# Second attention layer: weights divided early, values stationary, gate by channels

### What is the reference?

```python
def sink_softmax(sc, sink):
    m = jnp.maximum(jnp.max(sc, axis=-1, keepdims=True), sink)
    e = jnp.exp(sc - m)
    return e / (jnp.sum(e, axis=-1, keepdims=True) + jnp.exp(sink - m))

def swa_layer(x, norm_g, w_in, w_out, sinks, k_sh, v_sh, cos, sin):
    B, L, _ = x.shape
    q, gate = jnp.split(rms_norm(x, norm_g) @ w_in, 2, axis=-1)
    q = partial_rope(q.reshape(B, L, B_Q_HEADS, B_HEAD_DIM), cos, sin)
    o = swa_sink_attention(q, k_sh, v_sh, sinks)
    return x + (o * jax.nn.silu(gate)) @ w_out
```

### What was edited?

The exponentials are multiplied by the reciprocal of their sum before they are turned. The values become the stationary operand and the turned weights move, four heads in two halves of the output partitions, so the product comes out with channels on the partitions. The gate's units hold a block of 128 channels of the weights stationary and move 256 tokens (two channel blocks in each PSUM bank), so the gate has channels on the partitions too. The product of both is then used as it stands.

```diff
@@ scalar engine, step t
-                if t - 4 in O_TURN_AT:
-                    j = O_TURN_AT.index(t - 4)
-                    act.wait_ge(sem("ob_turned"), j + 1)
-                    for tok in range(2):
-                        cp = act.activation(obh[:, 4 * j:4 * j + 4, tok * P:tok * P + P],
-                                            ps[:, 5 + tok, :].rearrange("p (k q) -> p k q", q=P), ACT.Copy, scale=0.5)
-                    cp.then_inc(sem("obh_ready"), 1)
+                if t % 8 == 6 and t > 40:
+                    j = t // 8 - 5
+                    act.wait_ge(sem("gb_prod"), j + 1)
+                    act.activation(obh[:, 4 * j:4 * j + 4, :], gb2[:, :, :].rearrange("p b (c q) -> p (b c) q", q=T),
+                                   ACT.Copy, scale=0.5).then_inc(sem("obh_ready"), 1)
@@ vector engine, quad
-                    if n:
-                        dve.wait_ge(sem("b_o"), n)
                     own6(dve.reciprocal(st[:, 148:152], st[:, 144:148]))
+                    nk = (144, L)[n // 2 % 2]
+                    dve.tensor_tensor(eb_[:, :, 0:nk], eb_[:, :, 0:nk],
+                                      st[:, 148:152].unsqueeze(2).broadcast_to([P, 4, nk]), ALU.mult)\
+                       .then_inc(sem("b_norm"), 1)
                 for n in quads(t, 7):
                     j, tok, half = n // 4, n // 2 % 2, n % 2
                     dve.wait_ge(sem("b_pv"), n + 1)
-                    dve.tensor_tensor(ob[:, j, tok, half * 256:half * 256 + 256].rearrange("p (i d) -> p i d", d=BH),
-                                      ps[:, 2, 0:256].rearrange("p (i d) -> p i d", d=BH),
-                                      st[:, 148:152].unsqueeze(2).broadcast_to([P, 4, BH]), ALU.mult)\
-                       .then_inc(sem("b_o"), 1)
+                    k = 4 * j + 2 * half
+                    dve.tensor_copy(ob[:, k:k + 2, tok * P:tok * P + P],
+                                    ps[:, 2, 0:256].rearrange("p (k q) -> p k q", q=P)).then_inc(sem("b_o"), 1)
@@ vector engine, gate
             def gb(j):
 
+                if j:
+                    dve.wait_ge(sem("obh_ready"), j)
...
             def gb_times(j):
                 dve.wait_ge(sem("pair_read"), j * 2 + 10)
-                dve.tensor_tensor(gb2[:, :, :], gb2[:, :, :], ob[:, j, :, :], ALU.mult).then_inc(sem("gb_prod"), 1)
+                dve.wait_ge(sem("b_o"), 4 * j + 4)
+                y = gb2[:, :, :].rearrange("p b (c q) -> p (b c) q", q=T)
+                dve.tensor_tensor(y, y, ob[:, 4 * j:4 * j + 4, :], ALU.mult).then_inc(sem("gb_prod"), 1)
@@ tensor engine, quad
-                    pe.wait_ge(sem("b_exp"), n * 4 + 4)
+                    pe.wait_ge(sem("b_norm"), n + 1)
...
                     pe.wait_ge(sem("b_wt"), n + 1)
-                    for i in range(4):
-                        for kb in range(2 + tok):
-                            w = BLK[kb][1]
-                            mm = pe.matmul(ps[:, 2, i * BH:i * BH + BH], wtb[0:w, kb, i, :],
-                                           vb[0:w, kb, j * BH:j * BH + BH], start=kb == 0, stop=kb == 1 + tok)
+                    for kb in range(2 + tok):
+                        w = BLK[kb][1]
+                        for e in range(2):
+                            mm = pe.matmul(ps[e * BH:e * BH + BH, 2, 0:256], vb[0:w, kb, j * BH:j * BH + BH],
+                                           wtb[0:w, kb, e:4:2, :], start=kb == 0, stop=kb == 1 + tok)
                     mm.then_inc(sem("b_pv"), 1)
...
-                    if t > O_TURN_AT[0]:
-                        pe.wait_ge(sem("obl_ready"), len([x for x in O_TURN_AT if x < t]))
@@ tensor engine, gate
+            def gate_unit(t):
+
+                chunk, r = t // 8, t % 8
+                pe.wait_ge(lo_ready, units_before(G_B) + (t + 1))
+                for c in range(4):
+                    if r == 0 and c % 2 == 0:
+                        pe.wait_ge(sem("pair_read"), chunk * 2 + c // 2 - 1)
+                    y = ps[:, c // 2, c % 2 * T:c % 2 * T + T]
+                    for i in range(2):
+                        ws = [w[:, r % 4, i, c * P:c * P + P] for w in (whi, wlo)]
+                        for n, (w, x) in enumerate(((0, bxh), (0, bxl), (1, bxh))):
+                            mm = pe.matmul(y, ws[w], x[:, 2 * r + i, :], start=r + c % 2 + i + n == 0,
+                                           stop=r == 7 and i == 1 and n == 2, skip_group_check=True)
+                    if r == 7 and c == 1:
+                        mm.then_inc(sem("pair_done"), 1)
+                mm.then_inc(unit_used, 1)
...
-                if t in O_TURN_AT:
-                    pe.wait_ge(sem("gb_prod"), O_TURN_AT.index(t) + 1)
-                    turn(gb2, "ob_turned")
-                if t < 64:
+                if 32 <= t < 64:
+                    gate_unit(t)
+                elif t < 64:
                     tok_unit(*at(G_B, t), bxh, bxl, 2 * (t % 8), 0, t % 8 == 0, t % 8 == 7, t // 8)
```

### What does the profiler show before the change?

The page is one execution under the profiler, slowest core; times in us unless marked ns, Lnnn a source line. Parts: engine busy times, 40 slices in busy tenths (PEclk is TensorE's granted clock), DMA queues, the critical chain, the costliest instruction groups (busy, mean ns, idle before and its releaser), DMA issues.

```text
span 2562.2 us, 37859 instructions
## 1 busy us (share of the span) xinstructions
PE 2383.9 (93%) x14515; PEld 2126.5 (83%) x14515; DVE 1558.4 (61%) x1930; ACT 1087.0 (42%) x1630; POOL 117.2 (5%) x214
## 2 busy tenths in 40 slices
PE   1499999999899999999999989999999989999997
PEld 1378888887699989998899779888889988777786
DVE  7766677767578755566565655555556446544454
ACT  0144544433344444444344534344344444444443
POOL 0000100011100000000000000000000000000000
PEclk9999999999999999999999989999999999989899
DMA  9878888688657755555556534434344543433353
GB/s 401 312 250 291 278 261 275 228 278 315 229 198 273 267 181 170 194 181 195 183 176 203 180 100 152 133 127 132 127 129 135 169 153 107 133 99 99 99 165 115
DMA packets 219378, 492.87 MB, mean 192 GB/s; under 512 B 9347, under 2 KB 12105, under 8 KB 214121
## 3 DMA queue, kind: packets, MB, share of 16 engines
q1 hardware_dynamic: 195280, 415.27, 47.9%
q0 software_dynamic: 18752, 67.71, 8.1%
q10 hardware_dynamic: 5226, 8.21, 1.0%
HBM read 488.50 MB, written 2.10 MB: 191 GB/s over the span
## 4 chain that ended last, share of the span: by engine, by line
PE 81%; DVE 8%; DMA 4%; ACT 3%; issue 3%; POOL 0%; DVEq 0%; POOLq 0%; ACTq 0%; SPq 0%
PE ps L1462 36%; PE ps L1444 35%; DMA ada<-in_ada_w 3%; PE ps L1814 2%; DVE acc L944 2%; ACT whi L442 2%; DMA rawv<-in_ada_w 1%; DVE wlo L873 1%; PE ps L1479 1%; DVE acc L882 1%; PE ps L1682 1%; PE ps L1825 1%; PE ps L1806 1%; PE ps L1720 1%; DVE ntmp L924 1%
## 5 line engine op out<-in xcount | busy, mean ns | idle before, releaser
L873 DVE TENSOR_TENSOR wlo<-raw,whi 128x1024 fp32r<-128x1024 f32 x720 | 873.8, 1223 | 723.0 <-ACT whi L442 721.4
L442 ACT ACTIVATE whi<-raw 128x1024 fp32r<-128x1024 f32 x720 | 755.7, 1058 | 888.5 <-PE ps L1444 462.8
L1462 PE MATMUL ps<-xth,whi 128*128 128x256 f32 x1408 | 399.6, 284 | 5.1 <-DVE xtl L908 4.1
L1462 PE MATMUL ps<-xtl,whi 128*128 128x256 f32 x1408 | 398.5, 283 | 0.0
L1462 PE MATMUL ps<-xth,wlo 128*128 128x256 f32 x1408 | 398.5, 283 | 0.0
L1462 PE MATMUL ps<-xmh,whi 128*128 128x272 f32 x1088 | 326.2, 300 | 2.1 <-DVE bxl L908 2.0
L1462 PE MATMUL ps<-xmh,wlo 128*128 128x272 f32 x1088 | 318.0, 292 | 0.0
L1462 PE MATMUL ps<-xml,whi 128*128 128x272 f32 x1088 | 316.9, 291 | 0.0
L1462 PEld LDWEIGHTS ps<-xth,whi 128*128 128x128 f32 x1408 | 270.2, 192 | 7.0 <-DVE xtl L908 5.2
L1462 PEld LDWEIGHTS ps<-xtl,whi 128*128 128x128 f32 x1408 | 270.3, 192 | 0.1
L1462 PEld LDWEIGHTS ps<-xth,wlo 128*128 128x128 f32 x1408 | 270.3, 192 | 0.0
(11 more groups left out here) (239 smaller groups left out, 3558.6 us busy)
## 6 DMA issues: line engine op xcount, KB each, us to landing
raw<-in_a_w_in SPq DMA_DIRECT2D x128, 1024.0 KB, 5.3
raw<-in_ffn_w_up SPq DMA_DIRECT2D x88, 1024.0 KB, 5.1
ada<-in_ada_w POOLq DMA_DIRECT2D x128, 512.0 KB, 4.6
raw<-in_a_w_out SPq DMA_DIRECT2D x48, 1024.0 KB, 5.2
raw<-in_ffn_w_down SPq DMA_DIRECT2D x44, 1024.0 KB, 5.1
rawv<-in_ada_w SPq DMA_DIRECT2D x32, 1024.0 KB, 7.2
raw<-in_b_w_in SPq DMA_DIRECT2D x32, 1024.0 KB, 5.3
raw<-in_b_w_out SPq DMA_DIRECT2D x16, 1024.0 KB, 5.2
```

Of the source, the lines that this page charges most:

```text
L442: act.activation(whi[:, r % 4], raw[:, r // 2, r % 2], ACT.Copy).then_inc(hi_ready, 1)
L873: dve.tensor_tensor(wlo[:, r % 4], raw[:, r // 2, r % 2], whi[:, r % 4].bitcast(F32), ALU.subtract).then_inc(lo_ready, 1)
L1462: mm = pe.matmul(ps[:, bank + c, 0:n_tok], ws[w], x[:, 2 * r + i, 0:n_tok], start=first and i == 0 and n == 0, stop=last and i == 1 and n ...
```

### How long did it take before?

| | |
|---|---|
| median of 3 runs | 2563.94 us |
| span of the profiled execution | 2562.2 us |
| tensor engine (PE) busy | 2383.9 us, 93% |
| vector engine (DVE) busy | 1558.4 us, 61% |
| scalar engine (ACT) busy | 1087.0 us, 42% |
| vector engine, one operation on 128x1024 (L873) | 1.22 us |
| granted clock, 2188 to 2330 us | 0.93 |
| granted clock, 2330 to 2440 us | 0.89 |

### What was predicted before the run?

The tensor engine was taken to set the pace. Gains of 31 to 49 and 4 us, against costs of 32 and 0 to 5 us, gave 2 us slower to 21 us faster: 2553 us, range 2536 to 2570 us.

### What happened to the run time?

The edit cost 0.95% of the run time.

The kernel after the change took 2589.07 us (median of four runs, 2587.17 to 2589.75) against 2564.09 us before: ratio 1.0095, 95% interval 1.0083 to 1.0107. It is slower by about 25 us, where 2553 us was forecast.

A forecast was written before the change was run, and what follows sets the result against it.

The forecast's parts named there:

- The gain of the products with the values: Attention quads: 80 products of 256 columns at 18 to 36 us replace 160 costing about 67 us, gaining 31 to 49 us.
- The turns of the gated result: Gated attention result: its four turns, about 1.03 us for 8 transpositions each, go away, gaining 4 us.
- The gate by channels: 32 gate units: 24 matmuls at 0.12 us replace 12 at 0.24 or 0.23, costing 0 to 5 us in all.
- The wait for the division: Before turning the weights: start put off by 3.2 or 0.8 us, mean 2.0 us, 32 us over 16 quads.
- The low clock after each pause: Tensor engine: the new pause in each quad lets the granted clock, already 0.89, fall for longer; no separate size given.
- the strongest way to a slower kernel: Attention stretch: products do not overlap and the clock falls for longer, ending near 2572 us; slower by over 0.2% given 0.20.
- The other condition named with it: Value products: the two output halves do not run side by side; 0.45 us per product, or half if they do.
- The forecast's sum: Whole kernel: gains from products and turns against costs of division wait and gate, from 2 us slower to 21 us faster.

### Why was the prediction wrong?

The kernel became slower by 0.95% (2589.07 against 2564.09 us), mainly because the division was put in front of the turning of the weights, at a place in the vector engine's order where it lies behind other work. With the division left out the changed kernel took 2524.64 us, a ratio of 0.9854 to the kernel before instead of 1.0095; with the division put ahead in the old kernel and nothing else changed, the old kernel went from 2561.77 to 2622.77 us. The division costs about 61 us in either kernel, and the rest of the change gains about 37 us.

- **The gain of the products with the values was forecast at 31 to 49 us; it measured 32.1 us, near the lower end.** The 160 products of 64 columns had kept the tensor engine busy for 57.85 us and not for 67: the forecast had scaled up one quad whose 12 products took 5.06 us at a mean granted clock of 0.74, where other quads took 3.90 us at 1.00. The 80 products of 256 columns take 25.75 us. Twelve turnings of 128 columns take 1.47 us; an estimate from that for the twelve records of six products, of twice the width and one behind another, is 2.9 us. The twelve take 1.81 us, and the records of the two output halves start less than 0.01 us apart in the trace: the halves run side by side. The Trainium skill, in "TensorEngine Tiling (Array Packing)", section "Performance Considerations", advises for a streaming side of 64 to exchange the stationary and the streaming operand and to tile the columns twice. The measured times, 57.85 and 25.75 us, agree.
- **The turns of the gated result, forecast at 4 us, are gone:** 32 matmuls, 4.1 us in the trace of before.
- **The gate by channels, forecast to cost 0 to 5 us, costs nothing that shows in the total.** With the gate units put back to 512 columns the changed kernel took 2586.54 us, a ratio of 1.0094 against 1.0095. The tensor engine was busy 1.7 us less in it and idle 3.2 us more: while the division sets the pace, a shorter unit only makes the wait longer.
- **The wait for the division was sized too small: 2.0 us in a quad, 32 us in all, was forecast; it measured 50.5 us over 16 quads, 3.2 us each.** The forecast took the start of the turning from two quads of before in which it came 8.3 us after the start of the scores, as the tensor engine had run part of the way at the lower clock (a mean of 0.79 and 0.74). In eleven of the other 14 quads it came after 6.4 to 7.9 us, in three after 9.0 to 9.2 us. The lines show a quad at full clock, then the scores of the first of the two quads, and the windows from scores to turning of both (the granted clock is the third number from the end):

```profile
2302.13 1.19 PE L1825 MATMUL ps<-kd,qtb 64*128 64x272 f32 x8
2308.99 1.50 PE L1806 MATMUL ps<-ident,eb__123 128*128 128x128 f32 x12
...
2364.86 2.18 PE L1825 MATMUL ps<-kd,qtb 64*128 64x272 f32 x8
```

```profile
2302.13:2308.99 6.86, 6.86 (x33) 5.15 (x33) 4.26 (x10) 2.37 (x10) 0.00 (x0) 1.00 0.10 39
2364.86:2373.15 8.29, 8.29 (x33) 6.25 (x33) 3.41 (x6) 2.83 (x10) 0.00 (x0) 0.79 0.01 6
```

A tensor engine at full clock reaches the turning earlier and waits longer. After the change the eight quads with 272 keys waited 3.5 to 4.7 us, 3.9 us in the mean, where the forecast had 3.2 us. The eight with 144 keys waited 0.8 to 5.5 us, 2.4 us in the mean, where it had 0.8 us; of these, only the two that again ran part of the way at the lower clock waited under 1 us. The turning now starts 8.2 to 12.5 us after the scores. The time at which the division ends (behind the exponentials, a cast of 1.05 us, a low part of 1.22 us, the sum and the reciprocal) had been read rightly from the trace, but it was compared with a late start of the turning.
- **The low clock after each pause was left out of the forecast's sum and named only as the strongest way to a slower kernel, at 2572 us; it is part of the main cause.** With the division the stretch of this layer ran at a mean granted clock of 0.91, without it at 0.97. The same 1481 matmuls were busy for 234.25 and 215.80 us: 18.5 us went to the lower clock, beside 46.5 us more of idle time, together the 65.0 us by which the stretch differs. (An estimate from the two means, 234.25 times 1 - 0.91/0.97, gives 14 us; the means count the idle time too.) Twelve turnings after a pause took 2.79 us instead of 1.47, which is close to the ratio of the two levels, 1.2 and 2.4 GHz. The Trainium skill, in "TensorE: Matmul & The Clock Gate", section "What's actually happening", says that throttled is the default state and that activity releases it. The rows behind the pause agree: a granted clock of 0.50 in those turnings. The other condition named with it, that the products do not overlap, did not come about.

The forecast's sum ran from 2 us slower to 21 us faster. Measured on the stretch, without the division the tensor engine is 41.8 us less busy than before, inside the 30 to 53 us that the forecast had for products, turns and gate together. With it the lower clock takes 18.5 us of that back, so 23.3 us less busy time remain against 46.7 us more idle time, and the stretch is 23.4 us longer.

That the place matters was shown by moving the same division up by one place, ahead of the low part that waits for the cast: 2539.74 us, ratio 0.9913, with idle time down from 55.1 to 26.7 us and busy time down from 234.25 to 217.47 us. So about 46 of the 61 us hang on the place. The division as such still holds the turning back by the other 15 us: without it the kernel takes 2524.64 us. The stationary values without the gate by channels, in a kernel with nothing else changed, were not run; their gain is read from the two traces alone.

### What carries over to other kernels?

An operation that moves from behind the last use of a result to the front of a chain costs the wait that it makes, not its own length: here 16.4 us of vector work became some 60 us. Read the chain at the place in the engine's order where the operation will stand, with what queues ahead of it, and compare it with the earliest time at which the waiting engine can arrive, at full clock. Here the pauses of some microseconds in a busy tensor engine cost a second time, in the matmuls behind them.

### What was not expected of the hardware?

Pauses in front of the turning cost more than their own length. In seven of the eight quads with 12 turnings these took 2.79 us, behind pauses of 3.5 to 4.7 us. With the division one place earlier in the vector engine's order, seven of the eight took 1.53 us, behind pauses of 1.8 to 2.1 us. Over the stretch, this move took 28.4 us of idle time away and 16.8 us of busy time with it. The length of a pause alone does not tell what the clock does behind it: in the kernel after the change, eight turnings behind a pause of 3.03 us took 1.06 us at a granted clock of 1.00, while in the kernel before eight turnings behind a pause of 2.27 us took 1.94 us at 0.50.
